# Attention loops of a twelve-stage float32 network: lower halves of weights one unit later on VectorE, and other PSUM banks and another order for the third mixer's outputs

**Profiler page.** How to read it: one execution, slowest core, us unless ns; L and a number is a source line. 1 busy time by engine, 2 the same in 40 slices (tenths; PEclk the granted TensorE clock), 3 DMA queues, 4 the chain that set the end, 5 groups by cost and what they waited for, 6 DMA issues and landing times.

```text
span 2026.5 us, 30090 instructions
## 1 busy us (share of the span) xinstructions
PE 1919.0 (95%) x13026; PEld 1742.0 (86%) x13026; DVE 1123.9 (55%) x1428; ACT 882.1 (44%) x1121; POOL 41.1 (2%) x62
## 2 busy tenths in 40 slices
PE   7999999979999988999999999999988998999998
PEld 5879997758998886998787999799977987889996
DVE  3665545546554666554555654555446757645453
ACT  3644443533443453443354444344435535544442
POOL 0000000000000000000000000000000000000000
PEclk9999999989999999999999999999999999999999
DMA  8636555434655642655663655466546325626552
GB/s 247 212 99 213 181 187 170 167 104 155 196 177 195 208 146 91 208 181 187 187 228 105 197 179 186 151 192 187 187 159 190 122 93 186 214 79 194 179 184 79
DMA packets 245961, 344.58 MB, mean 170 GB/s; under 512 B 9581, under 2 KB 211949, under 8 KB 245830
## 3 DMA queue, kind: packets, MB, share of 16 engines
q1 hardware_dynamic: 244816, 341.95, 52.2%
q10 hardware_dynamic: 918, 0.63, 0.1%
q0 software_dynamic: 96, 0.08, 0.0%
HBM read 341.51 MB, written 1.13 MB: 169 GB/s over the span
## 4 chain that ended last, share of the span: by engine, by line
PE 60%; DVE 8%; ACT 6%; issue 2%; DMA 2%; SPq 1%; POOL 1%; POOLq 0%; ACTq 0%
PE bank L396 32%; PE bank L410 24%; DVE w_lo L1268 4%; ACT w_hi L880 3%; DMA w_raw<-a_w_qkv 1%; PE bank L424 1%; PE bank L555 1%; ACT c_p L975 1%; DVE work L1356 0%; SPq L1875 0%; PE bank L545 0%; DVE resid L1359 0%; DMA w_raw<-c_w_qkv 0%; DVE resid L1344 0%; DVE stats L1316 0%
## 5 line engine op out<-in xcount | busy, mean ns | idle before, releaser
L1268 DVE TENSOR_TENSOR w_lo<-w_raw,w_hi 128x2048 fp32r<-128x2048 f32 (+1 forms) x309 | 698.7, 2262 | 649.8 <-ACT w_hi L880 649.1
L880 ACT ACTIVATE w_hi<-w_raw 128x2048 fp32r<-128x2048 f32 (+1 forms) x309 | 583.0, 1892 | 532.2 <-PE bank L396 239.9
L396 PE MATMUL bank<-xT_hi,w_hi 128*128 128x256 f32 x2496 | 713.1, 286 | 2.8 <-ACT b_silu_r L1079 2.8
L396 PE MATMUL bank<-xT_lo,w_hi 128*128 128x256 f32 x2496 | 707.3, 283 | 0.0
L396 PE MATMUL bank<-xT_hi,w_lo 128*128 128x256 f32 x2496 | 707.3, 283 | 0.0
L396 PEld LDWEIGHTS bank<-xT_hi,w_hi 128*128 128x128 f32 x2496 | 479.9, 192 | 13.0 <-issue 7.9
L396 PEld LDWEIGHTS bank<-xT_lo,w_hi 128*128 128x128 f32 x2496 | 480.0, 192 | 0.2
L396 PEld LDWEIGHTS bank<-xT_hi,w_lo 128*128 128x128 f32 x2496 | 479.9, 192 | 0.0
L410 PE MATMUL bank<-w_hi,xT_hi 128*128 128x256 f32 (+2 forms) x656 | 222.1, 339 | 30.4 <-DVE w_lo L1268 18.3
L410 PE MATMUL bank<-w_lo,xT_hi 128*128 128x256 f32 (+2 forms) x656 | 216.7, 330 | 0.0
L410 PE MATMUL bank<-w_hi,xT_lo 128*128 128x256 f32 (+2 forms) x656 | 216.5, 330 | 0.0
(11 more groups left out here) (274 smaller groups left out, 1786.4 us busy)
## 6 DMA issues: line engine op xcount, KB each, us to landing
w_raw<-ffn_w_gate_up SPq DMA_DIRECT2D x88, 1024.0 KB, 5.1
w_raw<-ffn_w SPq DMA_DIRECT2D x66, 1024.0 KB, 5.3
w_raw<-ffn_w_down SPq DMA_DIRECT2D x44, 1024.0 KB, 5.0
w_raw<-a_w_qkv SPq DMA_DIRECT2D x24, 1024.0 KB, 5.7
w_raw<-w_in SPq DMA_DIRECT2D x18, 1024.0 KB, 5.2
w_raw<-b_w_in SPq DMA_DIRECT2D x12, 1024.0 KB, 5.2
w_raw<-c_w_qkv SPq DMA_DIRECT2D x12, 1024.0 KB, 5.1
w_raw<-a_w_o SPq DMA_DIRECT2D x8, 1024.0 KB, 5.0
```

The lines of the kernel that those rows point to most:

```text
L396: mm = e.matmul(ps[:, m, :], w[wi][:, t, m * P:(m + 1) * P], x[ai][:, k0 + t, :], start=t == 0 and i == 0, stop=t == tiles - 1 and i == 2)
L880: e.activation(w_hi[u % SPLIT_SLOTS][:, 0:tiles * cols], raw[u % RAW_SLOTS][:, 0:tiles * cols], ACT.Copy).then_inc(*w_hi_full.next(u))
L1268: e.tensor_tensor(l, raw[u % RAW_SLOTS][:, 0:size], h.bitcast(F32), ALU.subtract).then_inc(*w_lo_full.next(u))
```

**Timings so far.**

| what | value |
|---|---|
| median of three runs | 2032.47 us |
| the profiled execution, its time | 2028.25 us |
| its span | 2026.5 us |
| mean granted clock of TensorE | 0.988 |
| TensorE busy | 1919.0 us (95%) |
| VectorE busy | 1123.9 us (55%) |
| ScalarE busy | 882.1 us (44%) |
| TensorE busy in 715 to 800 us (end of c's opening, its loop, its close) | by the windows 730 to 745: 13.44 of 15 us; 745 to 760: 13.38; 760 to 775: 13.54; 775 to 790: 9.09, at a granted clock of 0.81 |

**Reference program.**

```python
def differential_attention(x, w_qkv, lam..., g_norm, w_o, t5_table, lambda_init):
    q, k, v = jnp.split(x @ w_qkv, 3, axis=-1)      # 8 heads, two maps each
    ...
    p = jax.nn.softmax(logits, axis=-1)
    diff = p[:, :, 0] - lam * p[:, :, 1]
    out = einsum('bhqk,bkhe->bqhe', diff, v)
    out = rms_norm(out, g_norm) * (1.0 - lambda_init)
    return out.reshape(b, s, D_MODEL) @ w_o
# per layer
h = layer_norm(DN_ALPHA * h + mixer(h), ln1_g[i], ln1_b[i])
h = layer_norm(DN_ALPHA * h + swiglu(h, w_gate_up, w_down), ln2_g[i], ln2_b[i])
```

**Modification.** In stage c the turned probabilities of both blocks of keys go to one bank (6), the turned outputs also go to bank 6, and the values get bank 7, which they held in bank 6 before. VectorE makes the scaled outputs of job n after the softmax of job n + 2 (for the last two jobs: where they were). In the loops of a0, a1, c, d and x, `lo_to` is called with a number lower by one at the same places; `hi_to` is as before, and so is `close`, whose calls then make what is left.

```diff
             def turn_p(st, n, slots, blocks):
                 soft = at[st].soft
                 e.wait_ge(*dve_step.at((st, "p", n)))
+                one = st == "c"
                 for kb in range(blocks):
-                    clear(6 + kb)
+                    bk, c0 = (6, 2 * P * kb) if one else (6 + kb, 0)
+                    if kb == 0 or not one:
+                        clear(bk)
                     for i in range(slots):
...
-                    emptied[6 + kb] = [(act_step, (st, "pT", n, kb))]
+                    emptied[bk] = [(act_step, (st, "pT", n, kb))]
...
                 def out_turn(n):
-                    turn(a.o[:, n % 2, :], (st, "o", n), (7,), 2, [[(dve_step, (st, "o", n))]])
-                    emptied[7] = [(x_lo_full, ((st, "o", n), 0))]
+                    turn(a.o[:, n % 2, :], (st, "o", n), (6,), 2, [[(dve_step, (st, "o", n))]])
+                    emptied[6] = [(x_lo_full, ((st, "o", n), 0))]
...
-                        clear(6)
+                        clear(7 if st == "c" else 6)
...
-                            emptied[6] = [(dve_step, (st, "o", n))]
+                            emptied[7] = [(dve_step, (st, "o", n))]
...
+                def outputs(n):
+                    e.wait_ge(*pool_step.at((st, "o rsqrt", n)))
+                    for q in range(2):
+                        d = e.scalar_tensor_tensor(a.o[:, n % 2, q * P:(q + 1) * P], half(7)[:, q * P:(q + 1) * P], a.cst[:, n % 2, q:q + 1],
+                                                   a.gn[:, :], op0=ALU.mult, op1=ALU.mult)
+                    d.then_inc(*dve_step.next((st, "o", n)))
+
                 for what, n in order_qk:
                     if what == "F":
                         if n % 2:
-                            lo_to(u0 + 4 + n // 2 + 4)
+                            lo_to(u0 + 4 + n // 2 + 3)
                         continue
                     if what == "out":
                         if n[1] == 1:
-                            lo_to(uo + n[0] + 4)
+                            lo_to(uo + n[0] + 3)
                         continue
...
                             d.then_inc(*dve_step.next(*([(st, "p", n)] if q else [])))
+                        if n >= 2:
+                            outputs(n - 2)
                     elif what == "values":
...
                             power_ready(s, k / P, RMS_EPS * k, (st, "o mean", n))
-                            e.wait_ge(*pool_step.at((st, "o rsqrt", n)))
-                            for q in range(2):
-                                d = e.scalar_tensor_tensor(a.o[...], half(6)[...], s[:, q:q + 1], a.gn[:, :], op0=ALU.mult, op1=ALU.mult)
-                            d.then_inc(*dve_step.next((st, "o", n)))
+                            if n >= 6:
+                                outputs(n)
...
# mixer_d
-                    lo_to(u0 + 9 + c)
+                    lo_to(u0 + 8 + c)
# mixer_x
-                            lo_to(u0 + 12 + n // 2)
+                            lo_to(u0 + 11 + n // 2)
...
-                            lo_to(uo + n[0] + 4)
+                            lo_to(uo + n[0] + 3)
```

More of the change, by code:

```diff
@@ L541, in turn_p @@
                 e.wait_ge(*dve_step.at((st, "p", n)))
+                one = st == "c"
                 for kb in range(blocks):
-                    clear(6 + kb)
+                    bk, c0 = (6, 2 * P * kb) if one else (6 + kb, 0)
+                    if kb == 0 or not one:
+                        clear(bk)
                     for i in range(slots):
-                        tr = e.transpose(half(6 + kb)[:, i * P:(i + 1) * P], soft.p[:, n % 2, i, kb * P:(kb + 1) * P], ident[:, :])
-                    tr.then_inc(*turned.next((st, "p", n, kb)))
-                    emptied[6 + kb] = [(act_step, (st, "pT", n, kb))]
+                        tr = e.transpose(half(bk)[:, c0 + i * P:c0 + (i + 1) * P], soft.p[:, n % 2, i, kb * P:(kb + 1) * P], ident[:, :])
+                    if kb == blocks - 1 or not one:
+                        tr.then_inc(*turned.next((st, "p", n, kb)))
+                    emptied[bk] = [(act_step, (st, "pT", n, kb))]
             def heads_to_rows(st, n, b, values_of):
@@ L607, in mixer_ac @@
                                 for kb in range(b + 1):
-                                    mm = e.matmul(half(6)[:, q * P:(q + 1) * P], a.soft.pT[:, n % 2, kb, q, :],
+                                    mm = e.matmul(half(7)[:, q * P:(q + 1) * P], a.soft.pT[:, n % 2, kb, q, :],
                                                   a.v[:, kb, (2 * g + q) * P:(2 * g + q + 1) * P], start=kb == 0, stop=kb == b)
                             mm.then_inc(*psum_full.next((st, "values", n)))
-                            emptied[6] = [(dve_step, (st, "o", n))]
+                            emptied[7] = [(dve_step, (st, "o", n))]
                             if n == 7:
@@ L981, in copy_pT @@
                     dst = at[st].soft.pT[:, n % 2, kb, 0:slots, :]
-                    ps = half(6 + kb)[:, 0:slots * P].rearrange("p (i n) -> p i n", n=P)
-                    e.wait_ge(*turned.at((st, "p", n, kb)))
+                    one = st == "c"
+                    ps = half(6)[:, 2 * P * kb:2 * P * kb + slots * P] if one else half(6 + kb)[:, 0:slots * P]
+                    ps = ps.rearrange("p (i n) -> p i n", n=P)
+                    e.wait_ge(*turned.at((st, "p", n, blocks - 1 if one else kb)))
                     e.activation(reversed_block(dst) if backwards else dst, ps, ACT.Copy).then_inc(*act_step.next((st, "pT", n, kb)))
@@ L1004, in out_turned @@
                     g, b = jobs_gb[n]
-                    turned_hi(a.aT, b, (st, "o", n), 2, 2 * g, (7,))
+                    turned_hi(a.aT, b, (st, "o", n), 2, 2 * g, (6,))
                 for what, n in order_qk:
@@ L1039, in mixer_ac @@
                                     e.wait_ge(*act_step.last())
-                                sq = e.activation(a.square[:, :], half(6)[:, q * P:(q + 1) * P], ACT.Square, accum_out=a.cst[:, n % 2, q:q + 1])
+                                sq = e.activation(a.square[:, :], half(7)[:, q * P:(q + 1) * P], ACT.Square, accum_out=a.cst[:, n % 2, q:q + 1])
                                 sq.then_inc(*act_step.next((st, "squares", n, q)))
@@ L1462, in out_turned @@
                     g, b = jobs_gb[n]
-                    turned_lo(a.aT, b, (st, "o", n), 2, 2 * g, (7,))
+                    turned_lo(a.aT, b, (st, "o", n), 2, 2 * g, (6,))
+                def outputs(n):
[4 more added lines that the diff above has]
+                    d.then_inc(*dve_step.next((st, "o", n)))
                 for what, n in order_qk:
@@ L1502, in mixer_ac @@
                             power_ready(s, k / P, RMS_EPS * k, (st, "o mean", n))
-                            e.wait_ge(*pool_step.at((st, "o rsqrt", n)))
-                            for q in range(2):
-                                d = e.scalar_tensor_tensor(a.o[:, r, q * P:(q + 1) * P], half(6)[:, q * P:(q + 1) * P], s[:, q:q + 1], a.gn[:, :],
-                                                           op0=ALU.mult, op1=ALU.mult)
-                            d.then_inc(*dve_step.next((st, "o", n)))
+                            if n >= 6:
+                                outputs(n)
                             if n == 7:
```

**After the run.** New time over old: 0.9932, so faster.

With the change the kernel takes 2019.51 us (median of four runs, 2016.06 to 2022.56), against 2033.51 us before in the same comparison. The ratio is 0.9932 with a 95% interval of 0.9914 to 0.9949: 10.4 to 17.5 us faster, 13.8 in the middle. The forecast was 3 us.

A forecast was written before the change was run, and what follows sets the result against it. TensorE was taken to bound the kernel, 1919 of 2026.5 us busy. Stage c 8 us plus other loops 2 us less closes 6.7 us gave 3.3 us off 2032.5, about 2029 us, 8 times in 10 between 2020 and 2036.

The forecast's parts named there:

- The other four loops have little to win: Loops of a0, a1, d and x: 2 us gained for all four together, an estimate citing a 0.9 us wait in a1.
- Stage c gains 8 us: Loop of c: the turn's waits for bank 6, 8.5 us, go with values in bank 7; 0.5 us stays as new wait.
- The closes give back 6.7 us: Closes: the lower half left over costs 4.5 us at a0, c and a1 together, and about 2.2 us at x.
- x's term: Close of x: the lower half left over costs about 2.2 us.
- The slower case: Left-over lower half stalls TensorE twice per close, 3.5 us each; loops give only 5 us: 2041 us; slower by over 0.3%: 0.13.

**Why the prediction was wrong.**

The main cause of the result: VectorE is no longer held in front of the softmax. Every unit of weights is split in two: ScalarE makes its upper half, and VectorE subtracts that for the lower half. In the attention loops of the stages a0, a1, d and x VectorE used to stop for ScalarE's upper half before it made a lower half that nobody needed yet, and logits and normalisation queued behind. Making that lower half one unit later in these four loops alone, with nothing left over for the closes, made the kernel 8.7 us faster (ratio 0.9957, interval 0.9946 to 0.9968). The other half is the third mixer (stage c): its PSUM banks and its order of VectorE's steps alone gave 7.3 us (ratio 0.9964, interval 0.9947 to 0.9982). The lower halves that the whole change leaves over at the closes, the steps between a loop and the next stage, then take some 7 us back, by the traces.

**The other four loops have little to win, 2 us for all four. This is the step that failed.** They gave 8.7 us by time, and 4.4, 2.4, 1.7 and 1.0 us, 9.5 together, by the starts of the same products in the two traces. The step rested on one wait of 0.9 us in a1's loop and on an estimate for the rest. The largest stand was at the very start of a0's loop: TensorE stood 3.29 us for the logits' bank, while VectorE stood 1.53 us for an upper half and worked 2.29 us on the lower half. Reading a loop from its first score, and not from some time later, would have shown it. In a1's loop, too, the 0.9 us were one of three stands that ended with VectorE's softmax. The waits of TensorE before, in a0 (50 to 138 us, two lines), a1 (1030 to 1112 us, two lines beside the 0.9), d (1567 to 1660 us) and x (1735 to 1820 us):

```profile
PE bank L590 <- DVE a_s L1420: 3.3, 1, 3.3
PE bank L545 <- DVE a_s L1427: 0.7, 1, 0.7
PE bank L590 <- DVE a_s L1420: 0.8, 1, 0.8
PE bank L545 <- DVE a_s L1427: 0.6, 1, 0.6
PE bank L771 <- DVE d_s L1420: 2.0, 1, 2.0
PE bank L545 <- DVE x_p L1434: 0.4, 1, 0.4
```

With the 0.9 they come to 8.7 us, and none of them is left with the lower halves later in these four loops alone. With 9.5 in place of 2 the forecast's own sum, 8 + 9.5 - 6.7, is 10.8 us, and the time 2021.7, inside the range that was given.

**Stage c gains 8 us. The size was right, the reason half wrong.** By the traces c's loop gained 9.5 us with the whole change and 8.6 with the third mixer's part alone. The forecast read rightly that the turn of the probabilities (their transposition on TensorE, line 545 before) waited for its bank, number 6, and not for the probabilities. It then held that with the values in another bank only 0.5 us would be waited for. With the banks alone, VectorE's order as before, the kernel took 1.2 us less, with an interval that includes none at all (ratio 0.9994, 0.9982 to 1.0005): the turn then stood 7.4 us in all against 10.1 before, 3.3 of them for the turned outputs, the bank's new tenant, whose lower half VectorE makes just before the scaled outputs. With the banks in their new place, VectorE's own order makes the difference. Making the softmax of job n + 2 before the scaled outputs of job n takes out most of its standing for the root that GpSimd computes for them (6.5 us with the banks alone, 1.6 with the order as well), and the turn then stands 2.8 us. The order without the banks was not run, so what it would give by itself stays open. The Trainium skill's page Perfetto Trace Analysis, in its section Matmul Optimizations, advises to use all eight PSUM banks; no run here changes how many are used, and another assignment of the same banks brought 1.2 us by itself. The Trainium skill's page Perfetto Trace Analysis, in its section Optimization Strategies, says to work on the engines that block the critical path while the matmul engine stands idle, and the runs agree: the gain came with VectorE's order (ratio 0.9964 against 0.9994 with the banks alone).

**No gain of later lower halves was counted in stage c.** Later lower halves alone, in all five loops, made the kernel 9.8 us faster (ratio 0.9952), 5.7 us of it in c's loop by the traces; the mixer's part alone gave 8.6 there, both together 9.5. The gains do not add. They take out different standings of VectorE, the one for ScalarE's upper halves (6.1 us before, none left in c's loop), the other for GpSimd's root, but both shorten the same stand of TensorE, the turn of the probabilities: 10.1 us before, 4.5 with the lower halves alone, 2.8 with the mixer's part alone, 0.6 with both.

**The closes give back 6.7 us. Right for three of four closes, and in the total partly by luck.** The forecast held that the lower half left over delays the layer norm by 1.5 us at a0, c and a1. TensorE stood 1.40 us for the layer norm's rows at c's close, and as much at a0 and a1. At x the forecast 2.2 us, for which it had shown no row, did not come: TensorE waited 3.9 us more for lower halves, but 2.3 less for the rows and 1.6 less for the hand-on. After d's loop came 2.1 us for a late lower half that was not foreseen, about as much as x's term had too many. By the traces the closes cost 7.5 us. With the left-over lower half made inside the loops the stands at a0 and a1 and after d's loop are gone, c's has moved into its loop (2.0 us), and the kernel took 2010.95 us (ratio 0.9911, interval 0.9887 to 0.9935, which overlaps that of the whole change, 0.9914 to 0.9949).

**The slower case**, two stands at each close and 5 us gained in the loops, did not come: there was one new stand at each of a0, c and a1, and the loops gave 19.0 us by the traces.

**What to carry to other kernels.**

An engine that serves two streams in one order passes a wait in the one on to the other: where VectorE both prepares weights and makes a softmax, put the preparation where its input has been ready for long, one step behind its producer. Look then at what this leaves over at the end of the loop, and place it where TensorE does not wait for what follows: in front of the layer norm the 2.29 us of one lower half cost 1.4 us, inside the loops of a0 and a1 nothing that the traces show, at the end of c's loop 2.0 us. When a wait is put down to a buffer, ask who the buffer's new tenant is and which engine frees it: here another bank brought 1.2 us, within the noise, while VectorE freed it at nearly the same point of its order.

**What the runs showed of the hardware.**

The 3.29 us stand of TensorE in a0's loop was dearer than its length. The windows of the kernel before at 60, 64, 68 and 71.4 us (busy time of each engine with its instructions, granted clock, share and rate of DMA):

```profile
60.00:64.00 4.00, 3.54 (x32) 3.22 (x30) 2.47 (x2) 1.92 (x1) 2.45 (x4) 1.00 0.97 318
64.00:68.00 4.00, 1.16 (x8) 0.77 (x8) 2.69 (x9) 1.91 (x10) 0.00 (x0) 0.95 0.81 252
68.00:71.40 3.40, 3.40 (x18) 3.24 (x17) 1.29 (x1) 2.07 (x3) 0.00 (x0) 0.56 0.68 278
71.40:75.00 3.60, 3.60 (x32) 3.60 (x31) 3.34 (x14) 2.08 (x8) 0.00 (x0) 1.00 0.27 94
```

After a stretch in which TensorE was busy 1.16 of 4 us, the granted clock was 0.56 for 3.4 us, so most of it at the lower of its two levels, 1.2 GHz: 18 matmuls there against 32 in 3.6 us right behind. After the change TensorE was busy 3.62 of 4 us in the same place and the clock stayed at 1.00, which is part of the 4.4 us that a0's loop gained by the traces:

```profile
64.00:68.00 4.00, 3.62 (x30) 3.11 (x29) 4.00 (x14) 4.00 (x12) 0.00 (x0) 1.00 0.93 311
```

The Trainium skill's page TensorE: Matmul & The Clock Gate, in its section What's actually happening, gives 1.2 GHz for an idle array and 2.4 GHz for a busy one; the trace agrees.

The time of one and the same kernel also differs from run to run, and its mean granted clock with it: 23 runs of the kernel before went from 2026.05 us (clock 0.987) to 2038.57 us (0.982), 12.5 us, nearly as much as the whole change gave.
